# Two norms behind down products: five squares added on GpSimd and three on TensorE, one weight item loaded and split in another order

### What does this kernel compute?

```python
def rms_norm(x, g):
    y = xf * lax.rsqrt(jnp.mean(xf * xf, axis=-1, keepdims=True) + EPS)
    return (y * g.astype(jnp.float32)).astype(x.dtype)

# first block, for each of two layers (width 1024, 256 tokens)
sh1, sc1, g1, sh2, sc2, g2 = adaln(c, ada_w[i], ada_b[i])
a_lat = modulate(rms_norm(h, norm_mix[i]), sh1, sc1)
...                                   # layer 0: window attention, layer 1: short_conv_mixer
h = h + g1 * y_lat
h = h + g2 * conv_ffn(modulate(rms_norm(h, norm_ffn[i]), sh2, sc2), ffn_w_up[i], ffn_conv[i], ffn_w_down[i])

# second block
u = rmsnorm(h, ln1[i])
proj = u @ w_in[i]                    # then attention, w_out, 32 experts (top 4), gate
```

### What was edited?

Norms 2 and 4: GpSimd adds squares 0 to 4 alone, and TensorE takes squares 5, 6 and 7 and the buffer, four matmuls into one sum. Norms 1 and 3 stay as they were. Norm 2 no longer interleaves its modulation products with its sums: the sums come first, then all the modulation products of group 10, and the wait for the seventh addition ahead of them is gone. In the order of loads the first two items of `sc_in` come ahead of the four modulation items (ada 40 to 43), not behind them. VectorE splits the first item of the next weight (`sc_in` 0, `w_in` 0) behind all eight additions, not ahead of the fifth.

Items take the six cells in turn, and modulation items start at an even cell. Before, ada 40 to 43 took cells 0 to 3 and `sc_in` 0 and 1 took cells 4 and 5; cell 4 was held by the last item of `down0`. Now `sc_in` 0 and 1 take cells 5 and 0, ada 40 to 43 cells 2, 3, 4 and 5, and `sc_in` 2 takes cell 0: ada 43 follows `sc_in` 0, and `sc_in` 2 follows `sc_in` 1.

```diff
--- before.py
+++ after.py
@@ -96,7 +96,7 @@
 NORM_GROUPS = {1: 9, 2: 10, 3: 11}
 ADA_BANK = [6 if g in NORM_GROUPS.values() else 7 for g in range(GROUPS)]
 RUNS = [("ada", 0, 8), ("qkv", 2, 2), ("ada", 8, 4), ("qkv", 4, 2), ("qkv", 0, 2), ("ada", 12, 24), ("win_out", 0, 4), ("ada", 36, 4), ("up0", 0, 22),
-        ("down0", 0, 11), ("ada", 40, 4), ("sc_in", 0, 12), ("sc_out", 0, 4), ("ada", 44, 4), ("up1", 0, 22), ("down1", 0, 11),
+        ("down0", 0, 11), ("sc_in", 0, 2), ("ada", 40, 4), ("sc_in", 2, 10), ("sc_out", 0, 4), ("ada", 44, 4), ("up1", 0, 22), ("down1", 0, 11),
         ("w_in", 0, 11), ("cmp", 0, 2), ("w_out", 0, 4), ("moe", 0, CELLS), ("gate", 0, 4)]
 
 
@@ -405,8 +405,10 @@
         x_gained, x_sq, x_acc = (sem(n) for n in ("x_gained", "x_sq", "x_acc"))
         x_acc_at = sq[:, 0, 0:T]
 
+        ADDED_CHUNKS = {1: KC - 1, 2: 5, 3: KC - 1, 4: 5}
+
         def added(n):
-            return (n - 1) * (KC - 2)
+            return sum(ADDED_CHUNKS[m] - 1 for m in range(1, n))
 
         X_ACC = added(5)
         OUT_ORDER = (0, 4, 1, 5, 2, 6, 3, 7)
@@ -642,7 +644,7 @@
                     pool.tensor_tensor(ff[:, j, T:TT], ffn_buf(2, j % 2), ffn_buf(1, j % 2), ALU.mult).then_inc(ffn_sem["act"], 1)
 
             def norm_squares(n):
-                for c in range(1, KC - 1):
+                for c in range(1, ADDED_CHUNKS[n]):
                     pool.wait_ge(norm_sq, 8 * n + c + 1)
                     if c >= 2:
                         pool.wait_ge(x_acc, added(n) + c - 1)
@@ -1384,7 +1386,8 @@
                     split_item(down, k)
 
                 dve.wait_ge(mod_ready, modulated(NORM_GROUPS[2 * L + 1]))
-                residual(ffn_sem["down"], T, 48 * L + 40, {4: (after, 0)}, KC * L)
+                residual(ffn_sem["down"], T, 48 * L + 40, {}, KC * L)
+                split_item(after, 0)
 
             def short_conv():
                 def rest(n):
@@ -1928,18 +1931,29 @@
                     pe.matmul(ps[:, NORMS[0]["bank"], 0:T], table("mean"), sq4[:, c % 4, :], start=(c == 0), stop=(c == KC - 1)).then_inc(norm_sum, 1)
 
             def norm(n):
+                bank, last = NORMS[n]["bank"], ADDED_CHUNKS[n]
+
+                def chunk(c):
+                    pe.wait_ge(norm_sq, 8 * n + c + 1)
+                    pe.matmul(ps[:, bank, 0:T], table("mean"), sq4[:, c % 3, :], start=(c == last), stop=(c == KC - 1)).then_inc(norm_sum, 1)
+
                 def sums():
-                    bank = NORMS[n]["bank"]
-                    pe.wait_ge(x_acc, added(n) + KC - 2)
-                    pe.matmul(ps[:, bank, 0:T], table("mean"), sq4[:, 3, :], start=True, stop=False).then_inc(norm_sum, 1)
+                    for c in range(last, KC - 1):
+                        chunk(c)
+                    pe.wait_ge(x_acc, added(n + 1))
+                    pe.matmul(ps[:, bank, 0:T], table("mean"), sq4[:, 3, :], start=(last == KC - 1), stop=False).then_inc(norm_sum, last)
                     pe.wait_ge(norm_sq, 8 * n + KC)
-                    pe.matmul(ps[:, bank, 0:T], table("mean"), sq4[:, (KC - 1) % 3, :], start=False, stop=True).then_inc(norm_sum, 7)
-
-                if n in NORM_GROUPS:
-                    pe.wait_ge(h_updated, NORMS[n]["ready"] - 1)
-                    ada(NORM_GROUPS[n], sums)
+                    pe.matmul(ps[:, bank, 0:T], table("mean"), sq4[:, (KC - 1) % 3, :], start=False, stop=True).then_inc(norm_sum, 1)
+
+                if n != 2:
+                    if n in NORM_GROUPS:
+                        pe.wait_ge(h_updated, NORMS[n]["ready"] - 1)
+                        ada(NORM_GROUPS[n], sums)
+                    else:
+                        sums()
                 else:
                     sums()
+                    ada(NORM_GROUPS[n])
 
             def window_qkv():
                 heads = table("head_mean")[:, 0:P:HD]
```

### What does the profiler show before the change?

The page is one execution under the profiler, slowest core; times in us unless marked ns, Lnnn a source line. Parts: engine busy times, 40 slices in busy tenths (PEclk is TensorE's granted clock), DMA queues, the critical chain, the costliest instruction groups (busy, mean ns, idle before and its releaser), DMA issues.

```text
span 1957.1 us, 29831 instructions
## 1 busy us (share of the span) xinstructions
PE 1832.1 (94%) x12110; PEld 1254.8 (64%) x12110; DVE 745.6 (38%) x1575; ACT 615.2 (31%) x1093; POOL 89.6 (5%) x108
## 2 busy tenths in 40 slices
PE   5988999989999997999999999999999999999997
PEld 4854899979899997967454444444444444444446
DVE  2575577546577744275321221221221221211216
ACT  3456455444455534365211111110110110110115
POOL 0000111010101101001000000000000000000001
PEclk8999999989999998989899999999999999999998
DMA  9638644445465553303999999999999999999991
GB/s 395 254 118 331 250 173 176 170 184 225 153 237 190 179 195 140 109 1 118 374 426 426 424 426 425 426 427 425 426 427 426 427 426 425 428 426 425 427 424 52
DMA packets 64942, 592.81 MB, mean 303 GB/s; under 512 B 6000, under 2 KB 9328, under 8 KB 10448
## 3 DMA queue, kind: packets, MB, share of 16 engines
q1 hardware_dynamic: 64416, 589.75, 73.8%
q10 hardware_dynamic: 432, 1.71, 0.2%
HBM read 590.39 MB, written 1.05 MB: 302 GB/s over the span
## 4 chain that ended last, share of the span: by engine, by line
PE 51%; DMA 28%; DVE 11%; ACT 7%; issue 3%; POOL 1%; SPq 1%; ACTq 0%; DVEq 0%; POOLq 0%
DMA ring<-in_experts 26%; PE ps L2351 15%; DVE wd_lo L1173 6%; ACT wd_hi L715 5%; PE ps L2361 3%; PE ps L1855 3%; PE ps L1851 3%; PE ps L1852 3%; PE ps L2338 2%; PE ps L1904 2%; PE ps L2120 2%; PE ps L2115 2%; PE ps L2116 2%; PE ps L1869 1%; PE ps L1870 1%
## 5 line engine op out<-in xcount | busy, mean ns | idle before, releaser
L2351 PE MATMUL ps<-ring,A 128*64 128x512 f32 x2112 | 468.5, 597 | 38.9 <-ACT A L1055 22.8
L2351 PEld LDWEIGHTS ps<-ring,A 128*64 128x64 f32 x2112 | 168.7, 137 | 333.8 <-issue 333.0
L1714 DVE TENSOR_TENSOR A<-ps,W 128x512 f32<-128x512 f32 x66 | 45.3, 687 | 788.9 <-PE ps L2388 788.9
L1173 DVE TENSOR_TENSOR wd_lo<-ring,wd_hi 128x2048 fp32r<-128x2048 f32 x107 | 245.4, 2297 | 188.0 <-ACT wd_hi L715 188.0
L1851 PE MATMUL ps<-aL_hi,wd_hi 128*128 128x256 f32 x1040 | 256.8, 285 | 3.7 <-ACT wd_hi L715 2.2
L1852 PE MATMUL ps<-aL_lo,wd_hi 128*128 128x256 f32 x1040 | 254.9, 283 | 0.0
L715 ACT ACTIVATE wd_hi<-ring 128x2048 fp32r<-128x2048 f32 x107 | 203.8, 1905 | 120.5 <-PE ps L2120 67.4
L2361 PE MATMUL ps<-ring,A 128*64 128x512 f32 x1056 | 233.9, 595 | 0.0
L1851 PEld LDWEIGHTS ps<-aL_hi,wd_hi 128*128 128x128 f32 x1040 | 199.3, 192 | 6.5 <-issue 5.2
L1852 PEld LDWEIGHTS ps<-aL_lo,wd_hi 128*128 128x128 f32 x1040 | 199.5, 192 | 0.1
L1044 ACT ACTIVATE A<-ps 128x512 f32<-128x512 f32 x66 | 39.4, 597 | 472.6 <-PE ps L2351 472.6
(11 more groups left out here) (362 smaller groups left out, 2219.6 us busy)
## 6 DMA issues: line engine op xcount, KB each, us to landing
ring<-in_experts SPq DMA_DIRECT2D x198, 2048.0 KB, 17.2
ring<-in_weights SPq DMA_DIRECT2D x161, 1024.0 KB, 5.2
hT<-in_x SPq DMA_DIRECT2D x1, 1024.0 KB, 7.7
hT<-in_ctx SPq DMA_DIRECT2D x1, 1024.0 KB, 15.0
hT<-in_weights SPq DMA_DIRECT2D x1, 1024.0 KB, 5.9
tab<-in_tables ACTq DMA_DIRECT2D x1, 768.0 KB, 10.1
out<-aT SPq DMA_DIRECT2D x2, 384.0 KB, 2.5
A<-in_tables SPq DMA_DIRECT2D x1, 548.0 KB, 5.8
```

The source lines that it names most:

```text
L1173: dve.tensor_tensor(wd_lo[:, b], cell(PLAN[name]["first"][k]["cell"]), wd_hi[:, b].bitcast(F32), ALU.subtract).then_inc(split_lo, 1)
L1714: dve.tensor_tensor(m_gl[:, j].rearrange("p c h n -> p (c h) n"), ps[:, 6 + j, :].rearrange("p (c n) -> p c n", c=8), b_up[:, bass.ds(e * ...
L2351: mm = pe.matmul(ps[h * CAP:(h + 1) * CAP, 4 + j, :], xg[:, c, :], w[:, c, h], start=(c == 0), stop=(c == KC - 1))
```

### What were the times without the change?

| what | value |
|---|---|
| median of 3 runs | 1959.42 us (1959.37 to 1959.73) |
| profiled execution, its own time | 1958.98 us |
| its span in the trace | 1957.1 us |
| granted TensorE clock, mean | 0.979 |
| busy: PE, PEld, DVE, ACT, POOL | 1832.1, 1254.8, 745.6, 615.2, 89.6 us |
| chain that ended last, by engine | PE 51%, DMA 28%, DVE 11%, ACT 7%, issue 3%, POOL 1% |
| loads of 1 MB dense items (ring<-in_weights) | 161, median 5.2 us from issue to landing |

### Did it help?

Change in run time: -0.21%.

The changed kernel took 1955.02 us (median of 19 runs, 1952.01 to 1959.27), the kernel before 1959.42 us (19 runs beside it); the ratio is 0.9979, 95% interval 0.9973 to 0.9985, so about 4.1 us less. The profiled execution took 1955.02 us, with a span of 1953.0 us against 1957.1.

The account below looks back on a forecast made before the run. Behind both down products the chain through additions, squares, GpSimd's sums, root and reciprocal was taken to hold up TensorE. Gains of 3.3 + 0.3 + 1.0 = 4.6 us, passed on by later stages, gave 1954.8 us, range 1952.2 to 1957.8.

Parts of the forecast that it names:

- three terms: Gains summed for the whole kernel: 3.3 us at norm 4's reciprocal, 0.3 us at the clock, 1.0 us in norm 2.
- Norm 4, the path to the reciprocal: Behind `down1`: additions follow the product 0.72 us apart, reciprocal starts at the moved split's end, 739.3 not 742.61; 3.3 us won.
- The clock behind norm 4: At the next product's start: clock still at 1.2 GHz, but a little less of that left; 0.3 us won.
- Norm 2: the step that failed: Behind `down0`: squares and root about 7 us earlier, but ada 43 and `sc_in` 2 load late; 1.0 us kept.
- its last term: Norm 2: `sc_in` 2 lands near 445, rounded hardly before the 445.68 of the kernel before; 1.0 us of 7 kept.
- The way to no gain: Late ada 43 cell, late `sc_in` 2 and later clock cost norm 2 about 3 us, offsetting norm 4's 3.3: 1959.1 us.

### Why was the prediction right in its total, and wrong in one of its two halves?

The main cause of the gain is norm 4, the norm behind `down1`, and within it the path to the reciprocal: that starts 7.57 us behind the first addition after down1, where it started 11.03 us behind it. With the change in norm 4 alone the kernel took 1956.39 us against 1960.9 (ratio 0.9977, 0.9966 to 0.9989), as much as the whole change (0.9979); with the change in norm 2 alone it took 1961.29 us against 1960.9 (0.9996, 0.9984 to 1.0007).

- **The total.** Forecast 1954.8 us, 4.6 less; measured 1955.02, about 4.1 less by the ratio. Inside the range, and as near as this in part by luck: of its three terms one was 1.4 us too large (norm 2) and two were too small (by 0.2 us at the reciprocal and 0.7 us at the clock), and in the traces 2.0 us lost and 2.2 us won in code that no edit touched cancel.
- **Norm 4, the path to the reciprocal.** I reckoned that without the split of `w_in` 0 (VectorE's subtraction that makes the low part of the weight) between the additions to `hT` and without GpSimd's last sums the additions follow the product 0.72 us apart, and that the moved split then sets the start of the reciprocal: 3.3 us. It was 3.46 us, and the reciprocal does start as the split ends. This step was right, and the size too.
- **What makes it so** I had not seen. The split and GpSimd's additions of squares do not run side by side: an addition of 0.72 us took 2.60 us beside the split in the kernel before. With the split moved and GpSimd still adding seven squares, the stall moved too (2.84 us) and the kernel took 1960.03 us against 1960.9, no gain. With the squares divided anew and the split left in its place it took 1956.63 against 1959.46 (0.9984, 0.9975 to 0.9993). Only with both is GpSimd done before the split starts: its four additions end at 739.3 and the split starts at 739.42. With GpSimd adding seven squares and the split behind the reciprocal all six additions took 0.72 to 0.74 us, and the kernel took 1959.24 us against 1959.46, since the split then stood ahead of the scaling. The Trainium skill has a rule for it in "SBUF — State Buffer", section "SBUF: two separate sides": GpSimd shares a pair of ports with VectorE, and whichever comes first holds it for the whole instruction, against a VectorE operation with two inputs in SBUF as well. By that rule the split (ring and `wd_hi`, both in SBUF) blocks GpSimd and the additions to `hT` (one input in PSUM) don't; the traces agree, with 2.60 us beside the split and 0.73 to 0.74 us for the four of the changed kernel, which ran beside those additions.
- **The clock behind norm 4.** I put 0.3 us on it. The trace after shows first tiles at the lower clock for 3.4 us where it was 5.4, worth 1.0 us. With norm 4 changed alone, and so with the same norm 4, it was 5.5 us, worth nothing. So the 1.0 us is not shown to come from the change; a small term was reasonable, and its size could not be read from the trace before.
- **Norm 2: the step that failed.** I forecast that the square root of norm 2 (behind `down0`) would come 7 us earlier and that late cells, the ring buffers whose next load starts only when their last item is done with, would eat all but 1.0 us of it. The root did come early: 7.00 us. The copy of the modulation products ended up where I put it (15.78 us behind the first addition, from 18.38; 2.6 us won), held up by ada 43, the last modulation item, which waits for the cell of `sc_in` 0. But the next item, `sc_in` 2, whose load starts only behind the split of `sc_in` 1, took 6.1 us and not 5 to land, and was rounded 29.47 us behind the first addition instead of 29.06. What was left of the 7 us was not 1.0 but -0.4 in the changed kernel, and -0.1 with norm 2 changed alone. The reason was the right one and its last term mis-sized by 1.4 us: 1.1 us is the slower load, and 0.3 us was never in my own figures, since a landing near 445 against a rounding at 445.68 leaves 0.7 and not 1.0. Nothing of the 2.6 us won at the copy was passed on, as the rounding of `sc_in` 2 stood behind it and decided alone.
- **That the cells are the reason** was shown by loading only one item of `sc_in` ahead of the modulation items. It fits into the cell that was skipped, so that no load waits for a late split: TensorE's wait for the load of ada 43 (4.0 us) and its wait for the rounding of `sc_in` 2 (2.7 us) were gone, the clock stayed at its upper level there, that stretch was 7.65 us shorter than with the change as it is, and the kernel took 1948.05 us against 1960.9 (0.993, 0.9914 to 0.9946), in spite of a new wait of 2.5 us for a load in the next norm.
- **The way to no gain** that I named, norm 2 losing what norm 4 won by way of late cells and the clock, had the right sign in norm 2 and was much too large: 0.1 to 0.4 us lost, not 3.

### What carries over to other kernels?

When a load is moved ahead in a ring, write down for every item behind it whose cell it now takes and when that cell comes free: here the second item ahead cost 7.7 us, all that the earlier norm had won. A long VectorE operation with both inputs in SBUF, put beside a chain of GpSimd operations, stretched one of them in both places tried, by 1.9 and 2.1 us for an operation of 2.28 us; shorten the chain so that it ends first, or put the operation where GpSimd is idle. Two edits that brought the reciprocal forward by 2.05 us and by nothing when made singly brought it forward by 3.46 us together, so a part that brings nothing alone is not yet shown to be useless.

### What did the runs show of the hardware?

- A GpSimd addition of two 128x256 f32 tiles in SBUF took 0.72 to 0.74 us, and 2.60 or 2.84 us where it overlapped a VectorE subtraction of 2.28 us on two 128x2048 f32 inputs in SBUF. It ended 0.58 us behind that operation in both cases (736.94 against 736.36, 740.09 against 739.51), so it waited for its end and was not merely slowed. In norm 2 of the kernel before the same shows: 2.22 us, ended 0.59 us behind a split.
- VectorE's own time did not suffer: the split took 2.28 us with GpSimd's addition beside it and 2.23 to 2.28 us without.
- The lower clock came and went at different distances from the idle time before it, and the small matmuls in between don't explain it alone. In norm 4 of the kernel before it fell at 741.0 us, 4.5 us after the down product had ended, with four matmul passes of the norm after that product. In the changed kernel it fell at 746.0 us, 7.0 us after the product, with eight passes. With norm 4 changed alone, the passes were the same eight, and it fell at 741.8 us, 4.6 us after the product. Its length under the first tiles was 5.4, 3.4 and 5.5 us in these three traces. What decides between them is open. A forecast should give it a spread, not a value.
